# First layer's attention: one modulation unit and one pair of score products change places in TensorE's order

**Trace summary.** How to read it: one execution, slowest core, us unless ns; L and a number is a source line. 1 busy time by engine, 2 the same in 40 slices (tenths; PEclk the granted TensorE clock), 3 DMA queues, 4 the chain that set the end, 5 groups by cost and what they waited for, 6 DMA issues and landing times.

```text
span 1266.3 us, 13891 instructions
## 1 busy us (share of the span) xinstructions
PE 1178.7 (93%) x5521; PEld 517.9 (41%) x5521; DVE 282.3 (22%) x679; ACT 187.0 (15%) x439; POOL 56.5 (4%) x68
## 2 busy tenths in 40 slices
PE   4999999999988989989999999899999899889998
PEld 2445455443423333433354455643434334343433
DVE  1147532122010102011233343312020211102013
ACT  1224321010000000000121342210000001000010
POOL 0412000000000000000012110000000000000000
PEclk9999999999999999999999999799999999999999
DMA  9998999999999999999993769689999999999997
GB/s 375 392 384 319 411 420 427 427 417 409 429 427 429 429 429 428 429 429 427 418 388 100 257 232 373 268 354 422 373 429 429 428 429 429 428 429 429 428 424 306
DMA packets 60223, 494.07 MB, mean 390 GB/s; under 512 B 5506, under 2 KB 6674, under 8 KB 28948
## 3 DMA queue, kind: packets, MB, share of 16 engines
q1 hardware_dynamic: 57136, 485.85, 92.7%
q0 software_dynamic: 2864, 7.46, 1.9%
q10 hardware_dynamic: 180, 0.17, 0.0%
HBM read 490.69 MB, written 3.16 MB: 390 GB/s over the span
## 4 chain that ended last, share of the span: by engine, by line
PE 72%; DMA 21%; issue 3%; ACT 1%; DVE 1%; SPq 1%; POOL 0%; DVEq 0%
PE bank L1076 40%; DMA ring<-in_w_gate 13%; PE bank L851 11%; PE bank L861 4%; PE bank L1046 3%; DMA ring<-in_w_up 3%; DMA ring<-in_w_down 2%; PE bank L1037 2%; DMA ring<-in_w_in_ab 2%; PE bank L816 2%; PE bank L794 2%; PE bank L1098 1%; PE bank L838 1%; PE bank L899 1%; PE bank L1111 1%
## 5 line engine op out<-in xcount | busy, mean ns | idle before, releaser
L1076 PE MATMUL bank<-ring,hT 128*64 128x512 f32 x2688 | 609.7, 609 | 56.5 <-issue 28.4
L1076 PEld LDWEIGHTS bank<-ring,hT 128*64 128x64 f32 x2688 | 202.5, 140 | 440.7 <-issue 439.0
L851 PE MATMUL bank<-ring,hT 128*128 128x512 f32 x320 | 141.8, 601 | 4.0 <-DMA ring<-in_w_in_ab 2.4
L851 PEld LDWEIGHTS bank<-ring,hT 128*128 128x128 f32 x320 | 60.4, 192 | 79.6 <-issue 77.0
L1832 DVE TENSOR_TENSOR work<-work,bank 128x512 f32<-128x512 f32 x56 | 38.5, 688 | 188.9 <-PE bank L1046 188.7
L1825 DVE TENSOR_TENSOR work<-work,bank 128x512 f32<-128x512 f32 x32 | 22.0, 688 | 235.2 <-PE bank L1076 204.2
L1037 PE MATMUL bank<-work 128*128 128x128 f32 x512 | 61.6, 280 | 0.0
L1037 PEld LDWEIGHTS bank<-work 128*128 128x128 f32 x512 | 60.6, 198 | 0.0
L1383 ACT ACTIVATE hT<-bank 128x512 f32<-128x512 f32 x32 | 19.0, 595 | 261.5 <-PE bank L1128 261.5
L861 PE MATMUL bank<-ring,work 128*128 128x512 f32 x128 | 56.5, 594 | 0.3 <-DVE work L1651 0.3
L1873 DVE COPY work<-bank 128x512 f32<-128x512 f32 x14 | 9.7, 692 | 207.3 <-PE bank L1076 207.3
(11 more groups left out here) (213 smaller groups left out, 713.4 us busy)
## 6 DMA issues: line engine op xcount, KB each, us to landing
ring<-in_w_gate SPq DMA_DIRECT2D x64, 2048.0 KB, 16.5
ring<-in_w_up SPq DMA_DIRECT2D x52, 2048.0 KB, 17.2
ring<-in_w_down SPq DMA_DIRECT2D x52, 2048.0 KB, 16.9
ring<-in_w_mod SPq DMA_DIRECT2D x23, 2048.0 KB, 11.4
work<-in_w_up SPq DMA_DIRECT2D x8, 2048.0 KB, 18.5
ring<-in_w_down SPq DMA_DIRECT2D x12, 1024.0 KB, 15.6
ring<-in_w_in_c SPq DMA_DIRECT2D x6, 2048.0 KB, 20.9
ring<-in_w_in_ab SPq DMA_DIRECT2D x4, 2048.0 KB, 21.4
```

The costliest lines, as they stand in the source:

```text
L851: ins = pe.matmul(b[:, 0:n], hT[:, c, t * P:(t + 1) * P], w[:, c, 0:n], start=c == 0, stop=c == DC - 1)
L1076: ins = pe.matmul(bank[banks[j]][64 * e:64 * e + 64, :], lhs[:, 4 * h + c, 64 * e:64 * e + 64], weights(e, c, j), start=(h, c) == (0, 0), ...
```

**Timings so far.**

| what | before |
|---|---|
| median of three runs | 1269.52 us (1269.44 to 1270.35) |
| the profiled execution: time, span | 1268.11 us, 1266.3 us |
| TensorE (PE) busy | 1178.7 us, 93% |
| VectorE (DVE), ScalarE (ACT) busy | 282.3 us (22%), 187.0 us (15%) |
| chain that ended last, by engine | PE 72%, DMA 21%, issue 3%, ACT 1%, DVE 1% |
| DMA | 494.07 MB, mean 390 GB/s |

**Reference program.**

```python
def _modulation(cond, w, b):
    m = jax.nn.silu(cond) @ w + b
    return tuple(t[:, None, :] for t in jnp.split(m, 6, axis=-1))
...
for l in range(DEPTH):
    sh_p, sc_p, g_p, shf_p, scf_p, gf_p = _modulation(cond_ctx, w_mod[l], b_mod[l])
    sh_s, sc_s, g_s, shf_s, scf_s, gf_s = _modulation(c, w_mod[l], b_mod[l])
    hp = _adaln(xp, norm_mix[l], sh_p, sc_p)
    hs = _adaln(xs, norm_mix[l], sh_s, sc_s)
    if l % 2 == 0:
        aq, ak, av, bq, bk, bv = _ab_project(hp, w_in_ab[e], ...)
        op = _ab_mix(aq, ak, av, bq, bk, bv, lam, lam_init, b_subln[e], w_out_ab[e])
        ...
    xp = xp + g_p * op
    xs = xs + g_s * os_
    xp = xp + gf_p * _moe(_adaln(xp, norm_ffn[l], shf_p, scf_p), w_router, b_router, ...)
    xs = xs + gf_s * _moe(_adaln(xs, norm_ffn[l], shf_s, scf_s), w_router, b_router, ...)
```

**Change tried.** In the first layer's table the unit `("mod", 0, 2, 0)` moves from behind the values of turn 0 to between the scores of turns 0 and 1 and the prompt's fourth projection `("in", 3, 0)`, and the next unit of its group moves from turn 1 to turn 0. The scores of turn 4, the prompt's first, move from ahead of the values of turn 2 to behind them. The job in `experts` of TensorE up to which banks of the first layer must have been emptied is named anew. VectorE's and ScalarE's programs are as before, except for the counts they wait for.

```diff
@@ -109,9 +109,9 @@
     0: {"front": [("in", 0, 1), ("hT", 0, 0), ("in", 1, 1), ("in", 2, 1), ("in", 3, 1)],
         "head": [("mod", 0, 1, 0), ("in", 4, 1), ("mod", 0, 1, 1), ("in", 0, 0), ("mod", 0, 1, 2), ("in", 1, 0)],
         "keys": [("mod", 0, 1, 3), ("in", 2, 0)],
-        "scores": [("in", 3, 0)],
-        0: [("in", 4, 0), ("modT", 1), ("mod", 0, 2, 0)],
-        1: [("T", 0), ("mod", 0, 2, 1), ("mod", 0, 2, 2), ("mod", 0, 2, 3)],
+        "scores": [("mod", 0, 2, 0), ("in", 3, 0)],
+        0: [("in", 4, 0), ("modT", 1), ("mod", 0, 2, 1)],
+        1: [("T", 0), ("mod", 0, 2, 2), ("mod", 0, 2, 3)],
         2: [("modT", 2), ("mod", 1, 0, 0), ("mod", 1, 0, 1)],
         3: [("mod", 1, 0, 2), ("oT", 1), ("mod", 1, 0, 3)],
         4: [("wo", 0, 1), ("nextT", 0)],
@@ -137,6 +137,9 @@
             ("rt", 0), ("hT", 1, 0), ("hk", 0), ("pos",)]}}
 
 
+SCORES_BEHIND_VALUES = [(0, BATCHES - 2)]
+
+
 def banks_of(l, item):
 
     kind, rest = item[0], item[1:]
@@ -226,10 +229,14 @@
         for j in range(TURNS):
             t, b = turn(l, j)
             add(*[("PT", t, b, k) for k in range(pt_jobs(l, t, b))])
-            if j + 2 < TURNS:
-                add(*[("S",) + turn(l, j + 2) + (e,) for e in range(2)])
+            ahead = [("S",) + turn(l, j + 2) + (e,) for e in range(2)] if j + 2 < TURNS else []
+            late = (l, j) in SCORES_BEHIND_VALUES
+            if not late:
+                add(*ahead)
             add(*FILL[l].get((j,), []))
             add(("O", t, b))
+            if late:
+                add(*ahead)
             add(*FILL[l].get(j, []))
         names.append(None)
 
@@ -1016,10 +1023,13 @@
                 meanwhile(l, "scores")
                 for j in range(TURNS):
                     probs_transposed(l, j)
-                    if j + 2 < TURNS:
+                    late = (l, j) in SCORES_BEHIND_VALUES
+                    if j + 2 < TURNS and not late:
                         scores(l, j + 2)
                     meanwhile(l, (j,))
                     values(l, j)
+                    if late:
+                        scores(l, j + 2)
                     meanwhile(l, j)
 
             def experts(l):
@@ -1129,7 +1139,7 @@
                     ins.then_inc(m["ht_done"], 1)
 
 
-                last = number["modT", 1, 0] if l == 0 else number["pos", 1]
+                last = number["modT", 1, 1] if l == 0 else number["pos", 1]
                 before, behind = ([jobs[k][0] for k in range(last - 6, last + 1) if (bank_of(jobs[k][0]) is bank[1]) == first] for first in (True, False))
                 pe.wait_ge(*emptied_by(before[0]))
                 for t in range(TT):
```

**Effect.** Change in run time: +0.38%.

The changed kernel takes 1274.63 us (median of 10 runs, 1271.63 to 1278.6), the kernel before on the same chip 1269.48 us (10 runs, 1266.88 to 1272.47). The ratio is 1.0038 with a 95% interval of 1.0024 to 1.0052: slower by 4.8 us, between 3.0 and 6.6. The profiled execution took 1275.41 us, its span is 1273.6 us.

The account below looks back on a forecast made before the run. TensorE, with almost no free time in the first layer's attention, was taken to bound the kernel, its freed slots holding up the weights: 1269.5 + 2.5 delay + 0.6 clock, about 1272.6 us, between 1269.9 and 1274.8 us.

Parts of the forecast that it names:

- a delay of TensorE there reaches the end: First layer's attention: weights wait for slots TensorE frees, so its delay, about 2.5 us, reaches the end; earlier loads shorten nothing.
- a unit of modulation ahead of the projection delays everything hung on it: Ahead of the prompt's fourth projection: projection and its chain start later, values of turn 2 at about 127.7; 1.85 us.
- the scores behind the values cost their own time: Turn 2 of the first layer's attention: scores that stood in the wait now follow the values; about 0.7 us.
- The clock: Behind TensorE's idle of about 3.8 us: granted clock may fall, about 1.8 us lost; left open, 0.6 us added.
- The other side that the prediction named: Slots freed some 5 us earlier keep the DMA ahead, time ends at 1267.5 us; faster by over 0.2%: chance 0.09.

**Why the prediction was right.**

The kernel became slower, by 4.8 us (3.0 to 6.6) where 3.1 us had been forecast, and the measured 1274.63 us lie near the upper end of the range. The main cause: in the first layer's attention TensorE reaches the first output projection 3.92 us later, counted from the scores of turn 0 (48.14 us instead of 44.22, in one profiled execution of each kernel), and a delay there goes through to the end. The changed order of slots and loads is not the cause.

- That a delay of TensorE there reaches the end, while earlier loads do not shorten the time: shown from both sides. Counted from the start of the execution, the first output projection of the changed kernel starts 3.58 us later than before, and a product of VectorE in the experts, some 160 us further on, 3.58 us later as well (307.77 against 304.19 us). With unused products put into the old kernel in this stretch, which lengthened it by 7.08 us, and its loads in their old order, it took 1280.56 against 1270.70 us. With the modulation unit behind the projection and the scores in their old place, the slots came free early and TensorE kept its pace (44.21 us): 1269.32 against 1270.70 us, a ratio of 0.9979 to 1.0001. In the changed kernel the DMA gets ahead by 73 GB/s between 100 and 120 us, and falls back by 68 between 180 and 200 us and by 49 between 280 and 300 us, where TensorE is busy without a gap. The old kernel with the plain delay falls back as much (by 72 and 48) without having been ahead.
- That a unit of modulation ahead of the projection delays everything hung on it by its own length, 1.85 us: the values of turn 2 were forecast at 127.7 us and came at 127.35, in an execution that ran 0.34 us ahead. With this half of the change alone the stretch grew by 1.84 us and the time to 1272.81 against 1270.32 us. With the unit behind the projection instead, the 1.84 us were gone (a stretch of 44.87 us with the scores behind the values, of 44.21 with them in their old place, against 44.22 before). What decides is on which side of the projection the unit stands: GpSimd's power, VectorE's normalization, the exponentials and the copies hang on the projection and not on the unit.
- That the scores behind the values cost their own time, about 0.7 us: alone they lengthened the stretch by 0.63 us. They had stood in a wait, where they were free. Whether these 0.63 us alone make the kernel slower, the times do not show (1272.35 against 1270.32 us, ratio 0.9999 to 1.0038).
- The clock was the mis-sized term. The prediction forecast a wait of about 3.8 us, left open whether it lowers the granted clock, and put 0.6 us for a loss of about 1.8. The wait was 3.48 us, and in the profiled execution of the changed kernel the clock fell, to 0.50 between 128.5 and 131.5 us: values, scores, transposes and two units of modulation took 1.16, 1.23, 1.13 and 4.10 us instead of 1.08, 0.71, 0.75 and 3.64, together 1.44 us more. That is what the whole change costs above its two halves (3.92 - 1.84 - 0.63 = 1.45 us), since neither half alone showed a fall; the scores alone left a wait of 2.00 us, the modulation alone two, of 2.22 and 0.54 us. The row from which the loss of 1.8 us came was read as one idle time of 3.58 us; it holds two waits, of 0.74 and 2.85 us, and the matmuls behind the second took 1.69 us longer. Seven unused products in the wait, 1.73 us of work, did not take the fall away (a stretch of 48.14 us again). So no kernel here has the whole change without the fall, and whether it comes in every execution of the changed kernel is not shown. The Trainium skill, page "TensorE: Matmul & The Clock Gate", Part 1, states two levels of the clock, 1.2 GHz for an idle array and 2.4 GHz for a busy one; the trace agrees, with a granted clock of 1.00 in this stretch before and of 0.50 right behind the wait after.
- The other side that the prediction named, slots that come free early and bring the time to 1267.5 us, did not come about. A small gain from them is not excluded: with the early slots and no delay of TensorE the kernel took 1.4 us less (1269.32 against 1270.70), with an interval that just reaches no change.

Of the 4.8 us the stretch accounts for 3.92; the difference lies within the interval. That the plain delay of 7.08 us cost at least 9.1 us by the medians stays unexplained, and so does whether a part of the changed kernel's 4.8 us has the same origin.

**What to carry to other kernels.**

Before work is moved forward on an engine that is always busy, look at what hangs on the work that it passes: a unit that nobody waits for, put ahead of one that starts a chain through three other engines, delays the whole chain by its length, and the same unit directly behind cost nothing here and let the loads come as early. Work that stands in a wait is free there, and moved behind the wait it is not. Whether a delay is taken back is seen by following one and the same instruction through both traces; the ends of two single executions differed by 2.7 us here where the medians showed no loss. A longer wait of TensorE can cost more than its length, because what follows may run at half the clock.

**What the runs showed of the hardware that was not expected.**

- Unused products did not hold the clock: with 1.73 us of 128x128 products in the wait, and 1.92 us of idle time left, the granted clock was 0.91 from 120 to 140 us, as without them (one profiled execution). Waits of 2.00, 1.91 and 2.22 us in three other kernels at the same place left it at 1.00. The length of the last wait alone does not tell whether the clock falls.
- GpSimd's power of 128x28 numbers took 4.80 us, that of 128x4 1.03 us; the first of them is the longest single link between the projection and the values that the moved unit delayed.
- The granted clock of the whole execution varies for one and the same kernel: 0.971 to 0.981 over 35 executions of the kernel before, which took 1266.04 to 1277.73 us. Behind 304 us the profiled execution of that kernel gained 2.6 us on that of the kernel with the moved unit behind the projection and the scores in their old place, which was no slower in the medians; between 800 and 830 us the granted clock was 0.77 in the one and 0.72 in the other.
